# Conv chunks between attention heads, a norm taken tile by tile, and the next group's norm inside the second FFN

## The chip, the cores and the metric

The kernel runs on the 8 cores of one Trainium2 chip. Every core computes two of the 16 sequences with the same program and its own copy of the weights' stream; the cores exchange nothing. The metric is the device time of the slowest core. TensorE (PE) does the matmuls, ScalarE (ACT) the activations, VectorE (DVE) the element-wise work, GpSimd (POOL) a few rotary products and the issue of the weight transfers, SyncE (SP) the transfers of x.

## The reference, cut to what matters

One layer on x of 16 x 2048 x 1024 in float32:

```
x = x + 0.5 * swiglu(rmsnorm(x, ffn1_norm), ffn1_w_gate, ffn1_w_up, ffn1_w_down)   # D_FF 2816
proj = rmsnorm(x, mix_norm) @ w_in          # q_lat, kv_lat, k_rope, xc, gB, gC, gate logits
y_a = causal_block_attention(q, k, v) @ w_proj_attn      # 8 heads, 96-wide q and k, 64-wide v
u = gC * xc
z = conv_w[0] * up[:, :s] + conv_w[1] * up[:, 1:s + 1] + conv_w[2] * up[:, 2:s + 2]   # up: u padded by 2
y_b = (gB * z) @ w_proj_conv
merged = gates[..., :D_MODEL] * y_a + gates[..., D_MODEL:] * y_b
x = x + merged @ w_out
x = x + 0.5 * swiglu(rmsnorm(x, ffn2_norm), ffn2_w_gate, ffn2_w_up, ffn2_w_down)
```

Attention and the gated convolution both start from the same normed input and meet only in `merged`, so the order between them is free.

## The kernel before

A core walks its 4096 tokens in 8 groups of 512 (4 tiles of 128 tokens); groups 0 to 3 are one sequence, 4 to 7 the next. A group passes through these stages, one after the other on PE:

1. `ffn(xb, "f1", ...)`: `norm_to_hT` (L522) writes the normed, transposed group into `hT`; 22 gate and up pieces (L554, L558) give `actT`; 4 down pieces (L576) give 8 accumulators that DVE adds to x (L582).
2. `mixer`: `norm_to_hT` again, then the latent projections, head norms and rotary products tile by tile (L614 to L732, called m1 here), attention (L748 to L777), the transposes of its output (L784), 8 conv chunks (L805 to L826), 8 chunks of the gated merge (L838 to L864, called m4), and the output projection (L874, L877).
3. `ffn(xb, "f2", ...)`, as in 1, and the store of x.

`norm_to_hT`: DVE clears `ss` (L523), ACT squares and sums 4 tiles (L525), one `Ln` and one `Exp` on 128x4 values give the scales (L518, L520), then for each tile ACT scales it into `xn` (L531), PE transposes it (L537, 8 matmuls) into bank 6 or 7, and DVE multiplies it by the gain into `hT` (L540).

Attention of the group with index `gi` in its sequence has 4*gi + 4 key tiles for each of 8 heads. A step is one key tile: a score matmul into a rotating bank (L748), `Exp` on ACT into one of three `pt` buffers (L752), on the last 4 key tiles of a head a mask product on DVE (L756), and up to 4 value products on PE (L771) into bank 6 or 7. Scores are emitted two steps ahead (`LOOK = 2`). After a head DVE divides (L776, L777).

A conv chunk is 24 matmuls into three banks (xc, B and C). ACT copies the first bank (L809); DVE multiplies the third with it (L814), saves two columns (L816), does the three taps (L818, L822) and multiplies the second bank in (L826) to give one eighth of `convT`.

Each engine does its instructions in the order in which the Python code emits them; waits on other engines come from the `Dep` records. The six rotating banks are handed out by `psum()` in order of emission:

```
    def psum():
        i = rot["i"] % 6
        rot["i"] += 1
        return banks[i], d_bank[i]
```

Weights stream through 4 slots. `w_get` for piece i first issues pieces up to i + 3 on POOL's queue, each of which waits until PE has done with the piece that held its slot.

Of the kernel before, what the change touches and what calls it, by code (L numbers as in the profile page):

```python
# [311 lines left out]
def build_program(ng=NG, dbg=False, stop=None):  # L312
    stage = {"n": 0}

    def checkpoint(name):
# [281 lines left out]
    def mixer(xb, g):  # L597
# [199 lines left out]
        for c in range(8):  # L797
            wt, dw, F = w_get(f"conv{c}")
            wv = wt[:, 0:F].rearrange("p (k i m) -> p k i m", k=8, i=3)
            pxc, dpxc = psum()  # L800
            pgb, dpgb = psum()
            pgc, dpgc = psum()
            for (i_, pb_, dpb_) in ((0, pxc, dpxc), (1, pgb, dpgb), (2, pgc, dpgc)):
                for k in range(8):
                    op("pe", lambda e, k=k, i_=i_, pb_=pb_, wv=wv: e.matmul(pb_[:], lhsT=wv[:, k, i_, :], rhs=hT[:, k, :],  # L805
                                                                           start=(k == 0), stop=(k == 7)),
                       reads=[dw] + d_hT, writes=[dpb_], signal=(k == 7))
            b = c % 2
            op("act", lambda e, b=b, pxc=pxc: e.activation(out=xcs[b][:], in_=pxc[:], func=AF.Copy), reads=[dpxc], writes=[d_xcs[b]])  # L809
            if gi == 0:  # L810
                op("dve", lambda e, b=b: e.memset(ub[b][:, 0:2], 0.0), writes=[d_ub[b]])
            else:
                op("dve", lambda e, b=b, c=c: e.tensor_copy(out=ub[b][:, 0:2], in_=carry[:, c, :]), reads=[d_carry[c]], writes=[d_ub[b]])
            op("dve", lambda e, b=b, pgc=pgc: e.tensor_tensor(out=ub[b][:, 2:514], in0=pgc[:], in1=xcs[b][:], op=ALU.mult),  # L814
               reads=[dpgc, d_xcs[b]], writes=[d_ub[b]])
            op("dve", lambda e, b=b, c=c: e.tensor_copy(out=carry[:, c, :], in_=ub[b][:, 512:514]), reads=[d_ub[b]], writes=[d_carry[c]])  # L816
            cw0 = P_CW + c * 3
            op("dve", lambda e, b=b, cw0=cw0: e.tensor_scalar(out=zb[b][:], in0=ub[b][:, 0:512], scalar1=par[:, cw0:cw0 + 1],  # L818
                                                               scalar2=None, op0=ALU.mult),
               reads=[d_ub[b], d_par], writes=[d_zb[b]])  # L820
            for k_ in (1, 2):
                op("dve", lambda e, b=b, cw0=cw0, k_=k_: e.scalar_tensor_tensor(  # L822
                    out=zb[b][:], in0=ub[b][:, k_:k_ + 512], scalar=par[:, cw0 + k_:cw0 + k_ + 1], in1=zb[b][:],
                    op0=ALU.mult, op1=ALU.add),
                   reads=[d_ub[b], d_par, d_zb[b]], writes=[d_zb[b]])
            op("dve", lambda e, b=b, c=c, pgb=pgb: e.tensor_tensor(out=convT[:, c, :], in0=pgb[:], in1=zb[b][:], op=ALU.mult),  # L826
               reads=[dpgb, d_zb[b]], writes=[d_conv[c]])

# [142 lines left out]
```

How the kernel before makes its waits and increments, by code:

```python
    def _emit_waits(self, eng, deps):  # L112
        for semk, val in deps.items():
            if eng.known.get(semk, 0) >= val:
                continue
            for e2 in self.E.values():
                if e2.sem == semk:
                    assert val <= e2.count, f"wait on unsignaled event {semk} {val}>{e2.count}"
            eng.known[semk] = val
            h = self.sems[semk]
            eng.ops.append(lambda e, h=h, val=val: e.wait_ge(h, val))
            self.nwaits += 1
# [11 lines left out]
    def op(self, engname, fn, reads=(), writes=(), signal=True):  # L134
        eng = self.E[engname]
        reads = self._flat(reads)
        writes = self._flat(writes)
        self._emit_waits(eng, self._collect(eng, reads, writes))
        self.nops += 1
        if signal:
            eng.count += 1
            val = eng.count
            h = self.sems[eng.sem]
            eng.ops.append(lambda e, fn=fn, h=h: fn(e).then_inc(h, 1))
        else:
            val = eng.count + 1
            eng.ops.append(lambda e, fn=fn: fn(e))
# [29 lines left out]
    def final_wait(self, engname, semks):  # L177
        eng = self.E[engname]
        for semk in semks:
            h = self.sems[semk]
            v = self.dma_vals[semk]
            if v > 0:
                eng.ops.append(lambda e, h=h, v=v: e.wait_ge(h, v))
```

## Time and profile before

| what | value |
|---|---|
| median of 2 runs | 4327.84 us (4317.56 and 4338.12) |
| profiled execution: time, span of its slowest core | 4316.86 us, 4314.9 us |
| spans of the 8 cores | 4271.1 to 4314.9 us |
| mean granted TensorE clock of the cores | 0.890 to 0.894 |
| busy PE, DVE, ACT, POOL | 79%, 29%, 29%, 10% |
| mean DMA rate | 107 GB/s |

The profiled core is the slowest one. Times in its rows run from its first instruction. The granted clock is 1.00 where TensorE had 2.4 GHz and 0.50 where it had 1.2 GHz. The two sequences read alike, so each stage is read in groups 0 to 3.

### The profile page before, as it was taken

The numbers are of one execution on the slowest core, as the hardware profiler recorded it, in microseconds if no ns is written. First come the engines' busy times: TensorE is split into PE (matmuls) and PEld (weight loads), VectorE is DVE, ScalarE is ACT, GpSimd is POOL, SyncE is SP. The second block draws the span as 40 slices with busy tenths as digits, with TensorE's granted clock in tenths as the row PEclk, the third lists the DMA queues.
The fourth block names the chain that finished last, engine by engine and source line by source line (L and its number), as shares of the span: only waits on it lengthen the run. The fifth ranks groups of instructions, "written<-read, shape, count | busy, mean of one in ns | idle before, by whom it ended". The sixth has DMA issues, their size and how long they took to land.

```text
span 4314.9 us, 50838 instructions; the slowest of 8 cores (4271.1 to 4314.9 us)
## 1 busy us (share of the span) xinstructions
PE 3394.5 (79%) x17224; PEld 1614.0 (37%) x17504; DVE 1252.7 (29%) x2410; ACT 1248.6 (29%) x2211; POOL 425.8 (10%) x781
## 2 busy tenths in 40 slices
PE   7668894888948889488985788949889488894888
PEld 3333342433424334243433333424334243342434
DVE  2253113421143211423123421144211432114331
ACT  2232113421145211372123321144211442114620
POOL 1010011000110001100110100110001100011000
PEclk9879998799979999789998799978999799997999
DMA  8446892568914689126983468915689146791267
GB/s 152 81 74 107 139 173 39 86 110 160 156 24 81 106 150 163 28 45 115 151 155 66 86 111 162 156 26 95 113 156 159 23 79 111 139 156 28 49 108 142
DMA packets 93082, 459.71 MB, mean 107 GB/s; under 512 B 9760, under 2 KB 9760, under 8 KB 81568
## 3 DMA queue, kind: packets, MB, share of 16 engines
q0 software_dynamic: 84096, 422.61, 59.4%
q1 hardware_dynamic: 8736, 33.84, 2.2%
q8 instruction: 147, 2.41, 0.2%
q14 instruction: 103, 0.84, 0.1%
HBM read 862.22 MB, written 16.78 MB: 204 GB/s over the span
## 4 chain that ended last, share of the span: by engine, by line
PE 70%; ACT 10%; DVE 7%; issue 6%; DMA 5%; POOL 2%; ACTq 0%; DVEq 0%; POOLq 0%; SPq 0%
PE bank L576 15%; PE bank L554 13%; PE bank L558 12%; PE bank L805 8%; DMA wslot<-ws 5%; PE bank L874 3%; PE bank L846 3%; ACT junk L525 3%; PE bank L850 3%; PE bank L771 2%; ACT actT L752 2%; PE bank L838 2%; PE bank L748 2%; DVE hT L540 2%; PE bank L614 1%
## 5 line engine op out<-in xcount | busy, mean ns | idle before, releaser
L554 PE MATMUL bank<-hT,wslot 128*128 128x512 bf16 x2752 | 680.4, 388 | 32.7 <-DVE hT L540 30.2
L576 PE MATMUL bank<-wslot,actT 128*128 128x512 bf16 x2767 | 636.8, 392 | 63.9 <-DMA wslot<-ws 61.3
L558 PE MATMUL bank<-hT,wslot 128*128 128x512 bf16 x2753 | 660.9, 380 | 3.4
L501 POOL DMA_DIRECT2D wslot<-ws x584 | 309.7, 531 | 3204.1 <-PE bank L558 1289.1
L564 DVE TENSOR_TENSOR actT<-sg,bank 128x512 bf16<-128x512 f32 x352 | 242.1, 688 | 1016.0 <-PE bank L558 937.3
L562 ACT ACTIVATE sg<-bank 128x512 f32<-128x512 f32 x352 | 210.2, 597 | 942.5 <-PE bank L554 939.4
L576 PEld LDWEIGHTS bank<-wslot,actT 128*128 128x128 bf16 x2816 | 281.5, 100 | 419.2 <-issue 107.5
L554 PEld LDWEIGHTS bank<-hT,wslot 128*128 128x128 bf16 x2816 | 279.3, 100 | 372.2 <-issue 55.1
L558 PEld LDWEIGHTS bank<-hT,wslot 128*128 128x128 bf16 x2816 | 276.3, 98 | 336.1 <-issue 7.1
L752 ACT ACTIVATE actT<-bank,negM 128x512 bf16<-128x512 f32 (+3 forms) x640 | 349.3, 636 | 36.2 <-PE bank L771 12.4
L525 ACT ACTIVATE junk<-xres 128x1024 bf16<-128x1024 f32 x96 | 101.4, 1056 | 839.6 <-DVE ss L523 832.8
L805 PE MATMUL bank<-hT,wslot 128*128 128x512 bf16 x1504 | 337.9, 385 | 3.0 <-issue 1.8
L725 PE MATMUL bank<-identb,actT 128*96 128x128 bf16 x256 | 33.9, 314 | 349.6 <-POOL actT L595 349.6
L537 PE MATMUL bank<-identb,xn 128*128 128x128 bf16 x768 | 96.8, 305 | 254.8 <-ACT xn L531 239.8
L582 DVE SCALAR_TENSOR_TENSOR xres<-bank,xres 128x512 f32<-128x512 f32 x128 | 88.5, 692 | 613.3 <-PE bank L576 611.7
L748 PE MATMUL bank<-QT,KT 96*128 96x512 bf16 (+3 forms) x640 | 261.6, 424 | 3.5 <-ACT QT L730 3.3
L771 PE MATMUL bank<-Vc,actT 128*128 128x65 bf16 x2176 | 192.5, 209 | 65.1 <-DVE actT L756 33.8
L805 PEld LDWEIGHTS bank<-hT,wslot 128*128 128x128 bf16 x1536 | 153.0, 100 | 186.5 <-issue 13.0
L771 PEld LDWEIGHTS bank<-Vc,actT 128*128 128x128 bf16 x2176 | 128.6, 105 | 224.1 <-issue 219.2
L540 DVE TENSOR_TENSOR hT<-bank,par_sb 128x1024 bf16<-128x1024 bf16 x96 | 113.1, 1219 | 232.8 <-PE bank L537 232.4
L537 PEld LDWEIGHTS bank<-identb,xn 128*128 128x128 bf16 x768 | 74.2, 137 | 282.4 <-issue 282.4
L725 PEld LDWEIGHTS bank<-identb,actT 128*96 128x96 bf16 x256 | 27.9, 195 | 362.7 <-issue 362.7
(124 smaller groups left out, 2846.0 us busy)
## 6 DMA issues: line engine op xcount, KB each, us to landing
wslot<-ws POOLq DMA_DIRECT2D x360, 512.0 KB, 6.4
wslot<-ws POOLq DMA_DIRECT2D x64, 1408.0 KB, 19.6
wslot<-ws POOLq DMA_DIRECT2D x64, 896.0 KB, 9.3
wslot<-ws POOLq DMA_DIRECT2D x64, 768.0 KB, 8.4
xres<-x SPq DMA_DIRECT2D x8, 2048.0 KB, 9.5
wslot<-ws POOLq DMA_DIRECT2D x16, 1024.0 KB, 10.0
out<-xres SPq DMA_DIRECT2D x8, 2048.0 KB, 11.6
wslot<-ws POOLq DMA_DIRECT2D x8, 1344.0 KB, 21.6
```

Source lines behind the costliest of these rows:

```text
L501: [lambda e, s=s, off=off, F=F: e.dma_start(out=wslot[s][:, 0:F], in_=ws_d[:, off:off + F])],
L525: op("act", lambda e, tt=tt: e.activation(out=junk[:], in_=xres[xb][:, tt, :], func=AF.Square, accum_out=ss[:, tt:tt + 1]), reads=[d_x[xb] ...
L540: op("dve", lambda e, tt=tt, tv=tv: e.tensor_tensor(out=hT[:, :, tt * 128:(tt + 1) * 128], in0=tv, in1=par[:, gcol:gcol + 8, None].broadca ...
L554: op("pe", lambda e, k=k, wv=wv, bg=bg: e.matmul(bg[:], lhsT=wv[:, 0, k, :], rhs=hT[:, k, :], start=(k == 0), stop=(k == 7)), reads=[dw] + ...
L558: op("pe", lambda e, k=k, wv=wv, bu=bu: e.matmul(bu[:], lhsT=wv[:, 1, k, :], rhs=hT[:, k, :], start=(k == 0), stop=(k == 7)), reads=[dw] + ...
L562: op("act", lambda e, b=b, bg=bg: e.activation(out=sg[b][:], in_=bg[:], func=AF.Silu), reads=[dbg], writes=[d_sg[b]])
L564: op("dve", lambda e, b=b, bu=bu, c=c: e.tensor_tensor(out=actT[:, c, :], in0=sg[b][:], in1=bu[:], op=ALU.mult), reads=[d_sg[b], dbu], wri ...
L576: op("pe", lambda e, kk=kk, kc=kc, tt=tt, wv=wv, ab=ab: e.matmul(ab[:], lhsT=actT[:, kc, tt * 128:(tt + 1) * 128], rhs=wv[:, kk, :], start ...
L748: op("pe", lambda e, ps=ps, h=h, kt=kt, c0=c0, n=n: e.matmul(ps[:, 0:n], lhsT=KT[0:96, h, kt * 128:(kt + 1) * 128], rhs=QT[0:96, h, c0:512 ...
L752: op("act", lambda e, ps=ps, pb=pb, n=n: e.activation(out=pt[pb][:, 0:n], in_=ps[:, 0:n], func=AF.Exp, scale=sc, bias=negM[:]), reads=[dps ...
L771: op("pe", lambda e, j=j, jmin=jmin, pb=pb, kt=kt, h=h, Ov=Ov, last=last: e.matmul(Ov[:, j, :], lhsT=pt[pb][:, (j - jmin) * 128:(j - jmin ...
L805: op("pe", lambda e, k=k, i_=i_, pb_=pb_, wv=wv: e.matmul(pb_[:], lhsT=wv[:, k, i_, :], rhs=hT[:, k, :], start=(k == 0), stop=(k == 7)), r ...
```

## The change

It has four parts.

- The body of the conv loop becomes `conv_chunk(c)`, and attention calls `conv_chunk(h)` behind the last step of head h; the loop behind attention goes.
- `norm_to_hT` does square, `Ln`, `Exp` and scaling for one tile after the other, each on 128x1 columns with dependencies of their own; `ss` is still cleared once by DVE, at the same place in DVE's order.
- `ffn` gets `mid_hook`, called between its up and its down stage. In f2 of groups 0 to 6 the hook is `norm_to_hT` of the next group, and f1 of groups 1 to 7 no longer calls the norm.
- The output projection holds both halves of `w_out` and goes tile by tile over both halves, no longer half by half over the tiles.

```
     def norm_to_hT(xb, gcol):
-        op("dve", lambda e: e.memset(ss[:, 0:TPG], 0.0), writes=[d_ss])
-        for tt in range(TPG):
-            op("act", lambda e, tt=tt: e.activation(out=junk[:], in_=xres[xb][:, tt, :], func=AF.Square,
-                                                     accum_out=ss[:, tt:tt + 1]),
-               reads=[d_x[xb][tt]], writes=[d_junk, d_ss])
-        rsqrt_newton(rr[:, 0:TPG], d_rr, ss[:, 0:TPG], d_ss, TPG, 1.0 / D)
+        op("dve", lambda e: e.memset(ss[:, 0:TPG], 0.0), writes=d_ssc)
         for tt in range(TPG):
             b = tt % 2
...
+            c1 = slice(tt, tt + 1)
+            op("act", lambda e, tt=tt, c1=c1: e.activation(out=junk[:], in_=xres[xb][:, tt, :], func=AF.Square,
+                                                            accum_out=ss[:, c1]),
+               reads=[d_x[xb][tt]], writes=[d_junk, d_ssc[tt]])
+            op("act", lambda e, c1=c1: e.activation(out=n_ra[:, c1], in_=ss[:, c1], func=AF.Ln, scale=1.0 / D, bias=epsT[:]),
+               reads=[d_ssc[tt], d_epsT], writes=[d_rac[tt]])
+            op("act", lambda e, c1=c1: e.activation(out=rr[:, c1], in_=n_ra[:, c1], func=AF.Exp, scale=-0.5),
+               reads=[d_rac[tt]], writes=[d_rrc[tt]])
...
-    def ffn(xb, f, gcol):
-        norm_to_hT(xb, gcol)
+    def ffn(xb, f, gcol, do_norm=True, mid_hook=None):
+        if do_norm:
+            norm_to_hT(xb, gcol)
...
         checkpoint("ffnup")
+        if mid_hook is not None:
+            mid_hook()
...
-        for c in range(8):
+        def conv_chunk(c):
             wt, dw, F = w_get(f"conv{c}")
...
                    reads=[dOb, d_rec], writes=d_atok)
+                conv_chunk(h)
...
+        wo_ = []
         for hf in range(2):
-            wt, dw, F = w_get(f"wo{hf}")
-            wv = wt[:, 0:F].rearrange("p (k n) -> p k n", k=8)
-            for tt in range(TPG):
+            wt, dw, F = w_get(f"wo{hf}", hold=hf)
+            wo_.append((wt[:, 0:F].rearrange("p (k n) -> p k n", k=8), dw))
+        for tt in range(TPG):
+            for hf in range(2):
+                wv, dw = wo_[hf]
...
-            ffn(xb, "f1", P_G1)
+            ffn(xb, "f1", P_G1, do_norm=(g == 0))
...
-            ffn(xb, "f2", P_G2)
+            hook = (lambda xb=xb: norm_to_hT(1 - xb, P_G1)) if g + 1 < ng else None
+            ffn(xb, "f2", P_G2, mid_hook=hook)
```

Where the instructions move, in the order of each engine. Line numbers are those of either file: in the change score matmuls are L791, value products L814, mask products L799, conv matmuls L753, the conv chain on DVE L759 to L774.

PE, group 1, the end of one head and the start of the next, before:

```order
L748 MATMUL bank<-QT,KT 128x128
L771 MATMUL bank<-Vc,actT 128x65 x3
L748 MATMUL bank<-QT,KT 128x512
L771 MATMUL bank<-Vc,actT 128x65 x2
L748 MATMUL bank<-QT,KT 128x512
L771 MATMUL bank<-Vc,actT 128x65
L748 MATMUL bank<-QT,KT 128x512
L771 MATMUL bank<-Vc,actT 128x65 x4
```

The same place with the change:

```order
L791 MATMUL bank<-QT,KT 128x512
L814 MATMUL bank<-Vc,actT 128x65
L753 MATMUL bank<-hT,wslot 128x512 x24
L791 MATMUL bank<-QT,KT 128x512
L814 MATMUL bank<-Vc,actT 128x65 x4
L791 MATMUL bank<-QT,KT 128x512
L814 MATMUL bank<-Vc,actT 128x65 x4
L791 MATMUL bank<-QT,KT 128x512
L814 MATMUL bank<-Vc,actT 128x65 x4
L791 MATMUL bank<-QT,KT 128x384
L814 MATMUL bank<-Vc,actT 128x65 x4
L791 MATMUL bank<-QT,KT 128x256
```

Two scores of the next head stand ahead of the 24 conv matmuls, all others behind them. The fifth score behind them (the last row) takes the bank that the chunk's second product had, and waits for DVE.

DVE, group 0, from one head to the next, before:

```order
L776 RECIPROCAL rec<-bank 128x4
L777 TENSOR_TENSOR attn_tok<-bank,rec 128x4x64
L756 TENSOR_TENSOR actT<-actT,trib 128x128 x4
L776 RECIPROCAL rec<-bank 128x4
L777 TENSOR_TENSOR attn_tok<-bank,rec 128x4x64
```

The same place with the change:

```order
L820 TENSOR_TENSOR attn_tok<-bank,rec 128x4x64
L759 MEMSET ub 128x2
L762 TENSOR_TENSOR ub<-bank,actT 128x512
L764 COPY carry<-ub 128x2
L766 TENSOR_SCALAR actT<-ub,par_sb 128x512
L770 SCALAR_TENSOR_TENSOR actT<-ub,par_sb,actT 128x512 x2
L774 TENSOR_TENSOR convT<-bank,actT 128x512
L799 TENSOR_TENSOR actT<-actT,trib 128x128 x4
L819 RECIPROCAL rec<-bank 128x4
```

The whole conv chain stands ahead of the next head's mask products.

PE, the end of f2 and the start of the next group's f1, before and then with the change:

```order
L558 MATMUL bank<-hT,wslot 128x512 x8
L576 MATMUL bank<-wslot,actT 128x512 x176
L537 MATMUL bank<-identb,xn 128x128 x32
L554 MATMUL bank<-hT,wslot 128x512 x8
L558 MATMUL bank<-hT,wslot 128x512 x8
```

```order
L566 MATMUL bank<-hT,wslot 128x512 x8
L544 MATMUL bank<-identb,xn 128x128 x32
L586 MATMUL bank<-wslot,actT 128x512 x176
L562 MATMUL bank<-hT,wslot 128x512 x8
L566 MATMUL bank<-hT,wslot 128x512 x8
```

The 32 transposes of the next group's norm now stand ahead of the down matmuls.

## Rows read from the trace of the kernel before

**Rows 1.** The page: span, and the chain that ended last by engine.

```profile
span 4314.9 us, 50838 instructions; the slowest of 8 cores (4271.1 to 4314.9 us)
...
PE 70%; ACT 10%; DVE 7%; issue 6%; DMA 5%; POOL 2%; ACTq 0%; DVEq 0%; POOLq 0%; SPq 0%
```

**Rows 2.** Windows: attention of groups 0 to 3, then conv of group 0.

```profile
core 0: us, PE busy (x) PEld busy (x) DVE busy (x) ACT busy (x) POOL busy (x), PEclk, DMA share, GB/s
253.10:274.70 21.60, 16.91 (x112) 8.23 (x112) 10.41 (x47) 15.49 (x32) 0.00 (x0) 0.50 0.67 106
765.10:804.80 39.70, 34.92 (x272) 17.89 (x272) 11.84 (x47) 34.41 (x64) 0.00 (x0) 0.63 0.36 61
1290.80:1347.90 57.10, 46.58 (x432) 22.25 (x432) 11.83 (x47) 52.75 (x96) 0.00 (x0) 0.90 0.26 43
1836.90:1913.20 76.30, 63.89 (x592) 31.34 (x592) 11.89 (x47) 71.89 (x128) 0.00 (x0) 0.88 0.18 33
278.50:321.20 42.70, 42.54 (x189) 19.12 (x192) 24.20 (x49) 5.21 (x9) 3.71 (x7) 0.97 0.78 121
```

**Rows 3.** Timeline, group 0: end of f1's down stage and the mixer's norm.

```profile
start us, us, engine line op out<-in xcount [idle before <-releaser]
155.33 1.67 PE L576 MATMUL bank<-wslot,actT 128*128 128x512 bf16 x7
157.99 1.06 ACT L525 ACTIVATE junk<-xres 128x1024 bf16<-128x1024 f32 x1 [46.58 <-DVE ss L523]
162.94 1.28 ACT L518 ACT_TABLE_LOAD   x1
164.23 0.30 ACT L518 ACTIVATE n_ra<-ss,epsT 128x4 f32<-128x4 f32 x1
164.62 0.20 ACT L520 ACTIVATE rr<-n_ra 128x4 f32<-128x4 f32 x1
164.91 2.19 ACT L531 ACTIVATE xn<-xres,rr 128x1024 bf16<-128x1024 f32 x2
166.21 2.05 PE L537 MATMUL bank<-identb,xn 128*128 128x128 bf16 x16 [9.20 <-ACT xn L531]
168.72 2.12 PE L537 MATMUL bank<-identb,xn 128*128 128x128 bf16 x16 [0.46 <-DVE hT L540]
```

**Rows 4.** Timeline: end of group 0's f2, start of group 1's f1.

```profile
530.72 0.81 PE L576 MATMUL bank<-wslot,actT 128*128 128x512 bf16 x3
547.25 3.19 PE L554 MATMUL bank<-hT,wslot 128*128 128x512 bf16 x7 [1.88 <-DVE hT L540]
```

**Rows 5.** Windows: the first 2.6 us of that f1; m4's first 3.6 us.

```profile
547.20:549.80 2.60, 2.55 (x6) 0.88 (x6) 0.00 (x0) 0.00 (x0) 0.00 (x0) 0.50 0.78 192
325.40:329.00 3.60, 3.33 (x8) 1.30 (x10) 0.00 (x0) 0.00 (x0) 0.00 (x0) 0.53 1.04 163
```

**Rows 6.** Waits of PE: us in total, times, longest.

```profile
PE bank L576 <- DMA wslot<-ws: 61.3, 16, 5.1
```

**Rows 7.** Timeline, group 0: the last conv chunk, its chain on DVE, the start of m4.

```profile
319.74 1.46 PE L805 MATMUL bank<-hT,wslot 128*128 128x512 bf16 x6
321.44 0.69 DVE L814 TENSOR_TENSOR ub<-bank,actT 128x512 f32<-128x512 f32 x1 [1.31 <-PE bank L805]
324.61 0.69 DVE L826 TENSOR_TENSOR convT<-bank,actT 128x512 bf16<-128x512 f32 x1
325.44 0.51 PE L838 MATMUL bank<-convT,wslot 128*128 128x512 bf16 x1 [2.74 <-DVE convT L826]
```

**Rows 8.** Timeline, group 0: the transposes between attention and conv.

```profile
275.74 1.01 PE L784 MATMUL bank<-identb,attn_tok 128*128 128x128 bf16 x8 [1.03 <-DVE ub L811]
277.17 1.07 PE L784 MATMUL bank<-identb,attn_tok 128*128 128x128 bf16 x8 [0.41 <-ACT attnT L787]
```

**Rows 9.** Timeline, group 3: the first head of attention.

```profile
1836.95 1.44 PE L748 MATMUL bank<-QT,KT 96*128 96x512 bf16 x3 [0.41 <-ACT QT L730]
1837.63 9.22 ACT L752 ACTIVATE actT<-bank,negM 128x512 bf16<-128x512 f32 x16 [0.83 <-PE bank L748]
1846.09 0.59 DVE L756 TENSOR_TENSOR actT<-actT,trib 128x128 bf16<-128x128 bf16 x2 [0.25 <-ACT actT L752]
```

**Rows 10.** Windows: 30 us of group 2's f2, in the up stage.

```profile
1120.00:1150.00 30.00, 29.89 (x139) 13.58 (x140) 6.19 (x9) 5.08 (x9) 4.76 (x9) 1.00 0.99 155
```

More of the change, by code:

```diff
@@ L520, in rsqrt_newton @@
         op("act", lambda e: e.activation(out=dst, in_=ra, func=AF.Exp, scale=-0.5), reads=[d_nra], writes=[d_dst])
+    d_ssc = [Dep(f"ssc{i}") for i in range(TPG)]
+    d_rac = [Dep(f"rac{i}") for i in range(TPG)]
+    d_rrc = [Dep(f"rrc{i}") for i in range(TPG)]
     def norm_to_hT(xb, gcol):
-        op("dve", lambda e: e.memset(ss[:, 0:TPG], 0.0), writes=[d_ss])
-        for tt in range(TPG):
-            op("act", lambda e, tt=tt: e.activation(out=junk[:], in_=xres[xb][:, tt, :], func=AF.Square,
-                                                     accum_out=ss[:, tt:tt + 1]),
-               reads=[d_x[xb][tt]], writes=[d_junk, d_ss])
-        rsqrt_newton(rr[:, 0:TPG], d_rr, ss[:, 0:TPG], d_ss, TPG, 1.0 / D)
+        op("dve", lambda e: e.memset(ss[:, 0:TPG], 0.0), writes=d_ssc)
         for tt in range(TPG):
             b = tt % 2
-            op("act", lambda e, tt=tt, b=b: e.activation(out=xn[b][:], in_=xres[xb][:, tt, :], func=AF.Copy,
-                                                          scale=rr[:, tt:tt + 1]),
-               reads=[d_x[xb][tt], d_rr], writes=[d_xn[b]])
+            c1 = slice(tt, tt + 1)
[6 more added lines that the diff above has]
+               reads=[d_rac[tt]], writes=[d_rrc[tt]])
+            op("act", lambda e, tt=tt, b=b, c1=c1: e.activation(out=xn[b][:], in_=xres[xb][:, tt, :], func=AF.Copy,
+                                                                 scale=rr[:, c1]),
+               reads=[d_x[xb][tt], d_rrc[tt]], writes=[d_xn[b]])
             tb_, d_tb = banks[6 + b], d_bank[6 + b]
@@ L733, in mixer @@
                reads=[d_tk], writes=[d_KT[st]])
+        def conv_chunk(c):
+            wt, dw, F = w_get(f"conv{c}")
+            wv = wt[:, 0:F].rearrange("p (k i m) -> p k i m", k=8, i=3)
+            pxc, dpxc = psum()
+            pgb, dpgb = psum()
+            pgc, dpgc = psum()
+            for (i_, pb_, dpb_) in ((0, pxc, dpxc), (1, pgb, dpgb), (2, pgc, dpgc)):
+                for k in range(8):
+                    op("pe", lambda e, k=k, i_=i_, pb_=pb_, wv=wv: e.matmul(pb_[:], lhsT=wv[:, k, i_, :], rhs=hT[:, k, :],
+                                                                           start=(k == 0), stop=(k == 7)),
+                       reads=[dw] + d_hT, writes=[dpb_], signal=(k == 7))
+            b = c % 2
+            op("act", lambda e, b=b, pxc=pxc: e.activation(out=xcs[b][:], in_=pxc[:], func=AF.Copy), reads=[dpxc], writes=[d_xcs[b]])
+            if gi == 0:
+                op("dve", lambda e, b=b: e.memset(ub[b][:, 0:2], 0.0), writes=[d_ub[b]])
+            else:
+                op("dve", lambda e, b=b, c=c: e.tensor_copy(out=ub[b][:, 0:2], in_=carry[:, c, :]), reads=[d_carry[c]], writes=[d_ub[b]])
+            op("dve", lambda e, b=b, pgc=pgc: e.tensor_tensor(out=ub[b][:, 2:514], in0=pgc[:], in1=xcs[b][:], op=ALU.mult),
+               reads=[dpgc, d_xcs[b]], writes=[d_ub[b]])
+            op("dve", lambda e, b=b, c=c: e.tensor_copy(out=carry[:, c, :], in_=ub[b][:, 512:514]), reads=[d_ub[b]], writes=[d_carry[c]])
+            cw0 = P_CW + c * 3
+            op("dve", lambda e, b=b, cw0=cw0: e.tensor_scalar(out=zb[b][:], in0=ub[b][:, 0:512], scalar1=par[:, cw0:cw0 + 1],
+                                                               scalar2=None, op0=ALU.mult),
+               reads=[d_ub[b], d_par], writes=[d_zb[b]])
+            for k_ in (1, 2):
+                op("dve", lambda e, b=b, cw0=cw0, k_=k_: e.scalar_tensor_tensor(
+                    out=zb[b][:], in0=ub[b][:, k_:k_ + 512], scalar=par[:, cw0 + k_:cw0 + k_ + 1], in1=zb[b][:],
+                    op0=ALU.mult, op1=ALU.add),
+                   reads=[d_ub[b], d_par, d_zb[b]], writes=[d_zb[b]])
+            op("dve", lambda e, b=b, c=c, pgb=pgb: e.tensor_tensor(out=convT[:, c, :], in0=pgb[:], in1=zb[b][:], op=ALU.mult),
+               reads=[dpgb, d_zb[b]], writes=[d_conv[c]])
         checkpoint("m1")
@@ L796, in mixer @@
                    reads=[d_atok, d_QT, d_KT[0:TPG], d_V[0:TPG]])
-        for c in range(8):
[L798 to L827, printed above, removed]
         checkpoint("m3")
```

## The prediction, made before the result was known

> **What bounds the kernel now.** I read the page first: its chain of waits lies on PE for 70% of the span, and ACT, DVE and DMA hold the rest in pieces [rows 1]. So the time is matmuls plus the places where PE stands still, and an edit is worth what it does to those places or to PE's clock. Next I cut the trace into stages by windows and read PE's timeline at each seam. Attention is paced by ACT: the four stages have 32, 64, 96 and 128 exponentials in 21.6, 39.7, 57.1 and 76.3 us, 0.6 us a step in the long ones, and one head takes an eighth, 2.7, 5.0, 7.1 and 9.5 us. Conv is pure PE, 192 matmuls in 42.7 us, so 5.2 us a chunk at full clock. The granted clock differs: 0.50, 0.63, 0.90 and 0.88 in the attentions of groups 0 to 3, 0.97 in conv [rows 2]. Since PE keeps ACT's pace there, the low clock costs attention little; a dense stage pays in full for it.
>
> **The norm, tile by tile.** From the last down matmul (end 157.0) the first square starts 0.99 us later: it waits for DVE's clear, which stands behind the last addition to x. Then come four squares in 4.95 us (1.24 each), the table load 1.28, `Ln` 0.30 and `Exp` 0.20 (0.39 and 0.29 from start to start), and four scalings, 2.19 for two; the transposes end at 170.84, 12.85 us after the first square [rows 3]. The change leaves the clear where it is, so nothing starts earlier. Tile 0 is scaled after 1.24 + 1.28 + 0.39 + 0.29 + 1.06 = 4.3 us, and each further tile takes ACT 1.24 + 0.39 + 0.29 + 1.13 = 3.05, as three more pairs of `Ln` and `Exp` are in the line. The last scaling ends at 13.4, the last transposes at 13.4 + 0.24 + 1.03 = 14.7 us: 1.85 later than now, for 8 mixer norms, +15. Before an FFN the last product on DVE follows too (1.2): gate matmuls start at about 16.1 where now they start 547.25 - 531.53 - 0.98 = 14.7 us after the first square [rows 4], +1.35 for 9 norms, +12. Together **+27**. The table load isn't repeated: the rows show it before `Ln` alone, with `Exp` and the scalings under the same table [rows 3].
>
> **The next group's norm in f2.** Removed, 7 times, is the pause at the group's start, 547.25 - 531.53 = 15.7 us [rows 4], and the 2.6 us at clock 0.50 behind it, worth 1.3 [rows 5]: 17.0. Put in is a pause between up and down: 1.0 until the first square (DVE's clear now stands behind the last gated product instead) and 14.7 to the end of the transposes, 15.7 us, since in PE's order they stand ahead of the down matmuls. But PE already waits there for the down weights, 61.3 us in 16 stages, 3.8 each [rows 6], and that wait lies inside the new pause. I take the low clock at the start of the down stage as the same, since PE pauses ahead of it in both. 17.0 - (15.7 - 3.8) = 5.1, times 7: **-35**.
>
> **The seams around conv.** Now the last conv chain ends at 325.30, 4.1 us after conv's last matmul (321.20); PE's first m4 chunk waits 2.74 us for it, and resumes 4.24 us after that matmul [rows 7]. Behind the pause m4 has 3.6 us at 0.53, worth 1.7 [rows 5]. Between attention and conv PE does 16 transposes with 1.03, 0.41 and 0.22 us of waiting, 3.75 us in all [rows 8]. With the change the transposes follow the last chunk without the 1.03 and run while DVE does the chain. They take 1.4 (full clock) to 2.5 us, seven m4 matmuls 1.5, and 0.2 to 1.3 of the wait remains; either way 3.75 + 2.74 - 2.65 = 3.8 us are saved, and the low clock 1.7. 5.5 in 8 groups: **-44**.
>
> **Conv between the heads.** Let T be the end of a chunk's last matmul. The two scores ahead of the chunk have their exponentials done under it, the gain. But DVE's chain now stands ahead of the next head's masks until T + 4.1, and the score of that head's seventh step takes the bank that the chain reads last, so PE can issue it at T + 4.24 at the earliest [rows 7], with everything behind it.
> The Trainium skill (Perfetto Trace Analysis, Optimization Strategy) says that a gap that keeps returning can mean too little PSUM for the next tile; this rotation of six banks would be such a case, no row of before has that wait, and another bank would take it away.
> The first exponential follows its score by 0.68 us at the low clock, 0.45 at the full one; a head of 16 exponentials takes ACT 9.22; two masks take 0.59 [rows 9]. The stretch of PE from T to the next chunk is then:
> - group 0 (4 steps, all masked): 4.1 + 0.6 for two masks + 0.25 = 4.95, now 2.7;
> - group 1: seventh exponential from 4.7, the two left 0.8, mask and product 0.55: 6.05, now 5.0;
> - group 2: 4.7 + 3.2 + 0.55 = 8.45, now 7.1 (3.2 is 9.22 less ten steps of 0.6);
> - group 3: 4.7 + 5.6 + 0.55 = 10.85, now 9.5.
>
> That is 2.25 + 1.05 + 1.35 + 1.35 = 6.0 a head, with 7 such stretches a group and two sequences: **+84**, by waits alone. Each is 3 to 4 us of ACT with too little to do, so ACT's gain of 1.2 us a head is more than lost.
>
> **The clock of the chunks.** No row shows a chunk between heads. Below, its clock is conv's own and nothing is lost; above, every chunk starts low, as m4 does behind a shorter pause, and pays 1.7 for it [rows 5], 64 times 1.7 = 109, and more where the low clock returns within a chunk. I take the clock that the attention around it has now as the chance of a low start: (1 - granted clock)/0.5 is 1.00, 0.74, 0.20 and 0.24 [rows 2], sum 2.18, times 1.7, 8 chunks and 2 sequences: +59. What conv loses now, 3% of 42.7 us in 8 groups (the eight stages read alike), goes: -10. **+49**.
>
> **No cost.** The output projection has the same 64 matmuls, and its DVE additions still end before the clear that the norm waits for. Its two held slots come free up to half that stage later for f2's third and fourth pieces, and the norm behind it, some 16 us without weights, hides that. Conv weights are issued at the same places of POOL's queue and used later. SP's transfers don't move.
>
> **Sum.** 27 - 35 - 44 + 84 + 49 = +81 against the profiled execution's 4316.9: 4398. That execution lies 11 us under the median of the two runs, which are 21 us apart, so I leave it there: **4398 us, slower by 1.8%**. About 2%, 86 us, is what a measurement of this kernel can tell from no change.
>
> **Rivals.**
> - *Interleaving pays.* If DVE's chain is out of the way before the next head needs it (masks and banks free), a stretch is only 0.45 of fill, the exponentials but two, and 0.55: 1.8, 4.2, 6.6 and 9.0 instead of 2.7, 5.0, 7.1 and 9.5, so -2.7 x 14 = -38; the chunks keep the full clock (-10) and the rest stands: 4317 - 38 - 10 - 44 + 27 - 35 = 4217, faster by 2.3%. It decides at T + 1.0 in group 0 (the third step's mask) and T + 2.85 elsewhere (four exponentials behind the fill, when ACT runs dry); the chain's 4.1 us speak against it [rows 7]. For it speaks that ACT-bound and PE-bound work lie side by side now. The Trainium skill (Perfetto Trace Analysis, Optimization Strategy) advises just that: stages with different busiest engines may gain from being interleaved. Chance 0.11.
> - *The clock falls in nearly every chunk*, twice in groups 0 and 1: (2 + 2 + 1 + 1) x 1.7 x 16 = 163 in place of 59, so 4502; with one fall in each, 4448. For it: 0.50 in all of group 0's attention, and a new stall of 2 us or more in each stretch. Against: conv comes back to 1.00 soon now. Between these two, 4475, slower by 3.7%. Chance 0.20.
> - *Weights run short in f1.* The FFN's up stage runs with DMA busy for 0.99 of the time at 155 GB/s [rows 10], and the pause ahead of f1, in which the slots fill, goes. If each of 7 f1 then waits 5 to 10 us, 4433 to 4468. Against: during the pause in f2 all four down pieces land, so the next up pieces come in an idle queue. Chance 0.06.
> - *The hook hides nothing*, since the down weights come as late after the pause as without it: 7 x 3.8 = +27, 4425. Chance 0.03.
>
> The forecast has 0.60. Its own range is 4355 to 4440: 0.3 us of error in 56 stretches is 17, and half the clock term 30. It is over 2% (4403) in a little under half. So slower by over 2%: 0.26 of the forecast, 0.18 of the second rival, 0.03 of the last two, 0.47. Faster by over 2%: 0.09, the first rival without its near end. Within: 0.44. The range of 8 in 10 drops the first rival and the top of the second: from 4340 (clock term near nothing) to 4470.
>
> **What the changed profile would show.** From the start of attention to m4's undisturbed matmuls, groups 0 to 3 would take about 23, 11, 5 and 6 us longer (7 stretches, the chunks' clock, less 5.5). PE's waits would have a new row, a score on DVE's conv product, about 2 us long some 40 times, and in groups 0 and 4 value products waiting some 3 us for masks. The gap between f2's down and the next gate matmul would be under 1 us, the one between up and down near 15.7, with no row for the down weights in those seven. The mixer's norm would hold PE 1.85 us longer. I am wrong if the scores find their bank free (the first rival), if chunks hold 1.00 in groups 0 and 1, or if f1's gate matmuls wait for DMA.

## The result: slower by 5.4%, outside the range

The changed kernel takes 1.054 times as long as the kernel before (95% interval 1.0508 to 1.0572); the profiled execution took 4558.81 us against 4316.86. I had forecast 4398 us, at most 4470. Executions in which one die ran at a lower clock are left out of every comparison here; where too few were left for an interval, I say so.

The page of the changed kernel begins with its span and, in its part 4, the chain by engine:

```profile
span 4556.8 us, 51274 instructions; the slowest of 8 cores (4512.2 to 4556.8 us)
...
PE 65%; ACT 11%; DVE 9%; DMA 7%; issue 5%; POOL 2%; ACTq 0%; DVEq 0%; POOLq 0%; SPq 0%
```

Against [rows 1] DVE and DMA have grown at PE's cost. Cut into stages by PE's timeline, the 241.9 us between the two spans lie here (the forecast's terms beside them; a few us of the down stages and the output projection are in the first row):

| stage, whole program | predicted | measured |
|---|---|---|
| pauses of the norms, the seven in f2 among them | +27 | +22.8 |
| wait for the down weights, now inside f2's pause, 7 times | -27 | -27.4 |
| gate and up stages: f1 of groups 1 to 7 | -9 | +54.6 |
| gate and up stages: the other nine | 0 | +13.3 |
| m1, behind the mixer's norm | 0 | +19.8 |
| attention, conv, transposes and m4 | +89 | +158.8 |

The first two rows went as forecast, the other four did not. These are the slowest cores of the two profiles, core 0 before and core 2 after. By the middle values of all eight cores the whole is the same, +243 us, but f1 is +44, the other gate and up stages +10, m1 +13, the waits for down weights -20 and the down stages +6; the last row is +161.

**The norms.** The first norm of the mixer, ACT's timeline and then PE's:

```profile
158.99 1.06 ACT L531 ACTIVATE junk<-xres 128x1024 bf16<-128x1024 f32 x1 [46.06 <-DVE ss L527]
160.22 1.28 ACT L534 ACT_TABLE_LOAD   x1
161.51 0.29 ACT L534 ACTIVATE n_ra<-ss,epsT 128x1 f32<-128x1 f32 x1
161.90 0.20 ACT L536 ACTIVATE rr<-n_ra 128x1 f32<-128x1 f32 x1
162.19 1.15 ACT L538 ACTIVATE xn<-xres,rr 128x1024 bf16<-128x1024 f32 x1
...
163.48 1.01 PE L544 MATMUL bank<-identb,xn 128*128 128x128 bf16 x8 [5.48 <-ACT xn L538]
...
172.58 1.01 PE L544 MATMUL bank<-identb,xn 128*128 128x128 bf16 x8 [2.00 <-ACT xn L538]
```

ACT again waits for the clear of `ss` behind the last addition to x. Tile 0's transposes come earlier than in [rows 3], but the last end 173.59 - 158.99 = 14.6 us after the first square (forecast 14.7, before 12.85). That part of the sum was right.

**The norm in f2.** PE's timeline: the last transposes of group 1's norm, f2's down stage of group 0, and group 1's gate stage.

```profile
534.03 1.01 PE L544 MATMUL bank<-identb,xn 128*128 128x128 bf16 x8 [2.00 <-ACT xn L538]
534.84 40.01 PE L586 MATMUL bank<-wslot,actT 128*128 128x512 bf16 x176
574.69 1.89 PE L562 MATMUL bank<-hT,wslot 128*128 128x512 bf16 x8
```

Neither seam has a bracket: no wait for down weights, and no pause where [rows 4] has 15.7 us. But the up stage that follows takes 86.3 us. Two windows show it and, below, f1 of the same group before the change:

```profile
574.69:661.00 86.31, 77.26 (x353) 33.78 (x351) 15.12 (x22) 14.42 (x23) 11.60 (x22) 1.00 0.98 179
```

```profile
547.20:624.40 77.20, 76.84 (x343) 34.61 (x350) 14.44 (x21) 14.44 (x23) 11.12 (x21) 0.98 0.99 165
```

PE is busy for 77.3 us at a clock of 1.00, before for 76.8 us at 0.98; 9.0 us are waiting. PE's waits name what for, and they hold the two waits that I had forecast for attention as well (total, times, longest):

```profile
PE bank L814 <- DVE actT L799: 74.1, 68, 4.2
PE bank L791 <- DVE convT L774: 61.9, 28, 2.6
PE bank L562 <- DMA wslot<-ws: 52.6, 40, 4.0
PE bank L586 <- DMA wslot<-ws: 35.7, 10, 4.5
PE bank L791 <- DVE actT L799: 31.1, 14, 2.5
```

The L586 row fell from 61.3 us [rows 6]; the L562 row is new. The last row is the bank wait again, in group 1 of each sequence: DVE's masks follow the chain directly there and the profile names them, but a score reads no mask. So 28 + 14 = 42 scores wait some 2.2 us for their bank, where I had forecast some 40. DMA moves 179 GB/s in that f1, where it moved 165. What is added is x. SP's queue between f2 of group 0 and f1 of group 1, after and then before:

```profile
575.80 0.38 SPq L905 DMA_DIRECT2D out<-xres  x1
598.38 0.37 SPq L900 DMA_DIRECT2D xres<-x  x1
```

```profile
532.48 0.38 SPq L890 DMA_DIRECT2D out<-xres  x1
546.09 0.37 SPq L885 DMA_DIRECT2D xres<-x  x1
```

Before, the store of the old group and the load of the next one were issued in the pause ahead of f1, 14.8 and 1.2 us ahead of its first gate matmul at 547.25: the store landed within the pause, the load beside f1's first pieces, and no gate matmul waited for weights. Now both are issued behind f1's first gate matmul (574.69), the load behind the store's end, so 4 MB run beside f1's weights. Their time to landing, in the page's part 6, rises from 11.6 and 9.5 us to this:

```profile
xres<-x SPq DMA_DIRECT2D x8, 2048.0 KB, 24.4
...
out<-xres SPq DMA_DIRECT2D x8, 2048.0 KB, 20.7
```

**Attention and conv.** Windows of attention with conv and transposes of groups 0 to 3; then 3.6 us of m4 and 2.6 us of the gate stage behind a mixer:

```profile
257.98:355.69 97.71, 69.18 (x321) 30.66 (x322) 35.66 (x103) 21.36 (x43) 4.22 (x8) 0.77 0.49 85
807.24:915.83 108.59, 86.20 (x481) 39.27 (x482) 37.36 (x103) 41.16 (x75) 3.70 (x7) 0.78 0.45 77
1363.91:1492.46 128.55, 104.98 (x641) 49.78 (x642) 38.64 (x103) 60.87 (x107) 4.23 (x8) 0.76 0.37 65
1940.77:2080.42 139.65, 113.69 (x801) 57.32 (x802) 38.71 (x103) 80.50 (x139) 4.23 (x8) 0.83 0.34 60
355.60:359.20 3.60, 2.80 (x15) 1.20 (x13) 2.05 (x3) 0.79 (x2) 0.00 (x0) 1.00 0.70 118
440.50:443.10 2.60, 2.60 (x7) 0.95 (x8) 0.00 (x0) 0.00 (x0) 0.00 (x0) 0.50 0.03 6
```

Before, these four took 68.1, 85.7, 102.8 and 122.7 us. m4 starts at 1.00 where [rows 5] have 0.53, and takes 49.5 us instead of 53: the seam was forecast right. The stretches were forecast right in kind. Group 2, a chunk and what follows it, PE and DVE:

```profile
1387.72 7.21 PE L753 MATMUL bank<-hT,wslot 128*128 128x512 bf16 x23
...
1395.18 0.69 DVE L762 TENSOR_TENSOR ub<-bank,actT 128x512 f32<-128x512 f32 x1 [6.96 <-PE bank L791]
...
1398.38 0.69 DVE L774 TENSOR_TENSOR convT<-bank,actT 128x512 bf16<-128x512 f32 x1
...
1399.22 0.58 PE L791 MATMUL bank<-QT,KT 96*128 96x512 bf16 x1 [2.22 <-DVE convT L774]
```

The chunk ends at 1394.93, and the fifth score gets its bank 4.29 us later (forecast 4.24, from [rows 7]). In group 0 it is the masks:

```profile
286.82 6.63 PE L753 MATMUL bank<-hT,wslot 128*128 128x512 bf16 x24
...
297.83 0.27 PE L814 MATMUL bank<-Vc,actT 128*128 128x65 bf16 x2 [3.78 <-DVE actT L799]
```

What I had not seen is how much clock each such wait takes along. A chunk is 5.2 us at full clock; these are 7.2 and 6.6, and all 64 chunks take 431.4 us, where conv takes 339 in the kernel before:

```profile
L753 PE MATMUL bank<-hT,wslot 128*128 128x512 bf16 x1536 | 431.4, 449 | 0.5
```

The rest of group 2's stretch and the chunk behind it, as windows:

```profile
1399.20:1404.10 4.90, 4.54 (x34) 2.60 (x34) 0.90 (x4) 3.50 (x7) 0.00 (x0) 0.50 0.63 119
1404.15:1410.20 6.05, 6.05 (x27) 2.60 (x26) 0.68 (x3) 1.49 (x3) 0.00 (x0) 0.88 0.00 0
```

A wait of 2.22 us, and the granted clock is 0.50 from there into the next chunk.

### The profile page after: what moved, and what is told of

Same layout as the page of the kernel before. It is cut to its first block, busy times and chain, and to the rows that moved or that the text cites. A ratio compares the mean times of both kernels' runs of the same rounds, so it can differ in the third digit from the quotient of the medians.

```text
span 4556.8 us, 51274 instructions; the slowest of 8 cores (4512.2 to 4556.8 us)
## 1 busy us (share of the span) xinstructions
PE 3500.2 (77%) x17504; PEld 1645.5 (36%) x17504; DVE 1253.7 (28%) x2410; ACT 1290.6 (28%) x2355; POOL 425.4 (9%) x781
## 4 chain that ended last, share of the span: by engine, by line
PE 65%; ACT 11%; DVE 9%; DMA 7%; issue 5%; POOL 2%; ACTq 0%; DVEq 0%; POOLq 0%; SPq 0%
PE bank L586 14%; PE bank L562 11%; PE bank L566 11%; PE bank L753 9%; DMA wslot<-ws 7%; PE bank L889 3%; PE bank L862 2%; PE bank L858 2%; ACT xn L538 2%; ACT junk L531 2%; PE bank L850 2%; DVE actT L770 2%; PE bank L791 2%; ACT actT L795 2%; PE bank L624 1%
## 5 line engine op out<-in xcount | busy, mean ns | idle before, releaser
L562 PE MATMUL bank<-hT,wslot 128*128 128x512 bf16 x2816 | 682.3, 386 | 66.1 <-DMA wslot<-ws 52.6
L566 PE MATMUL bank<-hT,wslot 128*128 128x512 bf16 x2816 | 676.1, 384 | 0.0
L586 PE MATMUL bank<-wslot,actT 128*128 128x512 bf16 x2816 | 637.5, 390 | 35.7 <-DMA wslot<-ws 35.7
L753 PE MATMUL bank<-hT,wslot 128*128 128x512 bf16 x1536 | 431.4, 449 | 0.5
L562 PEld LDWEIGHTS bank<-hT,wslot 128*128 128x128 bf16 x2816 | 275.0, 99 | 417.8 <-issue 105.8
L586 PEld LDWEIGHTS bank<-wslot,actT 128*128 128x128 bf16 x2816 | 281.5, 100 | 388.9 <-issue 76.2
L566 PEld LDWEIGHTS bank<-hT,wslot 128*128 128x128 bf16 x2816 | 279.1, 99 | 343.6 <-issue 20.0
L791 PE MATMUL bank<-QT,KT 96*128 96x512 bf16 (+3 forms) x640 | 269.3, 440 | 96.2 <-DVE convT L774 61.9
L814 PE MATMUL bank<-Vc,actT 128*128 128x65 bf16 x2176 | 199.3, 216 | 100.9 <-DVE actT L799 74.1
L753 PEld LDWEIGHTS bank<-hT,wslot 128*128 128x128 bf16 x1536 | 169.0, 113 | 240.8 <-issue 121.1
L814 PEld LDWEIGHTS bank<-Vc,actT 128*128 128x128 bf16 x2176 | 144.0, 109 | 235.9 <-issue 206.4
## 6 DMA issues: line engine op xcount, KB each, us to landing
wslot<-ws POOLq DMA_DIRECT2D x64, 1408.0 KB, 20.7
xres<-x SPq DMA_DIRECT2D x8, 2048.0 KB, 24.4
out<-xres SPq DMA_DIRECT2D x8, 2048.0 KB, 20.7
```

The source lines that it names most:

```text
L562: op("pe", lambda e, k=k, wv=wv, bg=bg: e.matmul(bg[:], lhsT=wv[:, 0, k, :], rhs=hT[:, k, :], start=(k == 0), stop=(k == 7)), reads=[dw] + ...
L566: op("pe", lambda e, k=k, wv=wv, bu=bu: e.matmul(bu[:], lhsT=wv[:, 1, k, :], rhs=hT[:, k, :], start=(k == 0), stop=(k == 7)), reads=[dw] + ...
L586: op("pe", lambda e, kk=kk, kc=kc, tt=tt, wv=wv, ab=ab: e.matmul(ab[:], lhsT=actT[:, kc, tt * 128:(tt + 1) * 128], rhs=wv[:, kk, :], start ...
L791: op("pe", lambda e, ps=ps, h=h, kt=kt, c0=c0, n=n: e.matmul(ps[:, 0:n], lhsT=KT[0:96, h, kt * 128:(kt + 1) * 128], rhs=QT[0:96, h, c0:512 ...
L814: op("pe", lambda e, j=j, jmin=jmin, pb=pb, kt=kt, h=h, Ov=Ov, last=last: e.matmul(Ov[:, j, :], lhsT=pt[pb][:, (j - jmin) * 128:(j - jmin ...
```

## The experiments

First each part of the change by itself, then repairs. Ratios are to the kernel before, run beside it.

**Interleaving alone.** `conv_chunk(h)` behind each head, nothing else.

```
-        for c in range(8):
+        def conv_chunk(c):
...
+                conv_chunk(h)
```

> The kernel before with nothing but the conv chunks behind the heads of attention. Theory of the prediction: waits on DVE's conv chain (+84), the chunks' low clock (+49), less the seams (-44): +89, ratio 1.021. Theory after the result: the same three mechanisms, but each stall of PE on the chain is followed by the low clock in the next chunk in groups 0 to 2, and the stretch itself is longer for it; by the trace of the change +25, +18, +21 and +12 us in groups 0 to 3, twice: +155, ratio 1.036. If the loss of the change lay mostly elsewhere, under 1.015.

Measured: 1.0391 (1.0363 to 1.0419), granted clocks 0.872 to 0.876. Attention with conv takes 98, 108, 128 and 139 us in groups 0 to 3, as in the whole change. This is nearly three quarters of the loss.

**The hook alone**, with the norm as before.

> The kernel before with nothing but the next group's norm called between the up and the down stage of f2, as the kernel before writes the norm. Theory of the prediction: -35, ratio 0.992, f1's up stage at 77 us. Theory after the result: f1's up stage waits for weights and takes about 86 us, so that the hook loses 4 us a group: +31, ratio 1.007. In both, the pause between up and down is about 14 us in place of 4.

Measured: 1.0041 (1.0025 to 1.0057). f1's up stages take 84 to 88 us in groups 1 to 6 and 78.0 in group 7, where there is no load of x to follow the store. PE waits there for the same thing as in the whole change:

```profile
PE bank L555 <- DMA wslot<-ws: 51.4, 39, 4.0
```

**The hook with the transfers of x moved** behind the group's attention:

```
+            mixer(xb, g)
+            if g >= 1:
+                store_x(g - 1, after=d_attnT)
             if g + 1 < ng:
                 load_x(g + 1)
-            mixer(xb, g)
...
-            store_x(g)
...
+        store_x(ng - 1)
```

> As the hook alone, but the store of x of group g-1 and the load of x of group g+1 wait for the attention of group g, so that they no longer run beside f1's up stage. If these 4 MB are what makes f1's weights late: up stage of f1 back at 77 to 78 us, ratio 0.992 (-35). If the weights are late because the pause is gone in which the four slots fill: up stage at about 86 us as in the hook alone, ratio 1.007.

Measured: 0.9905 (0.9883 to 0.9926). All seven f1 up stages take 76.1 us, and the row above is gone; the gate matmuls' row on the page names no DMA:

```profile
L555 PE MATMUL bank<-hT,wslot 128*128 128x512 bf16 x2816 | 679.5, 385 | 13.5 <-DVE hT L540 13.4
```

So the prefetched norm does give what I gave it, about 1%, if nothing else lands in the place of the pause.

**The tile-wise norm alone**, with the new order of the output projection.

> The kernel before with the norm tile by tile and the output projection tile by tile, without hook and without interleaving. Theory of the prediction: 1.85 us later for m1 and 1.35 later for gate matmuls, 24 norms: +40 with f1's norms included, ratio 1.009. Theory after the result: the low clock also lasts some 2 us longer behind a norm whose transposes lie 3 us apart: +1.8 us more in each FFN's up stage and +1.5 in m1: about +70, ratio 1.016. If tile by tile pays by overlap, under 1.000.

Measured: 1.0137 (1.0119 to 1.0155), about 57 us. By the middle values of the eight cores, 41 of them are the longer pauses of 24 norms; m1 takes 678 us in all instead of 664, the gate and up stages 11 more, the down stages 9 less. In the first 14 us of the eight m1 stages the time at the low clock rises from 34 to 59 us. Why the low clock lasts longer behind four short gaps in the transposes than behind one long gap I did not separate; the runs show only that it belongs to this part.

**Interleaving, with one wait taken away.** ACT copies the chunk's second product to SBUF, so no score waits for DVE's last operation.

```
+            op("act", lambda e, b=b, pgb=pgb: e.activation(out=gbs[b][:], in_=pgb[:], func=AF.Copy), reads=[dpgb], writes=[d_gbs[b]])
...
-... in0=pgb[:], in1=zb[b][:], op=ALU.mult),
+... in0=gbs[b][:], in1=zb[b][:], op=ALU.mult),
```

> Interleaving alone, and ACT copies a chunk's second product out of its bank, so that no score waits for DVE's last conv operation. Theory (two waits on DVE's chain, the bank and the masks, make the stretches): the row of the score waiting for the conv product, 62 us, is gone; the value products that wait for masks, 74 us, stay or grow. The stretches of groups 2 and 3 shorten by 2.4 us each, those of group 1 by 0.7, and ACT's copy costs 0.6 a chunk there: -77 + 29 = -48 us, a ratio of about 1.028 where interleaving alone gave 1.039. Rival (the low clock of the chunks is the whole loss, the waits are beside it): no gain, 1.039 to 1.046 with the copies.

Measured: 4384.10 and 4376.71 us against 4313 to 4318, 1.015 (two executions, no interval). The wait of 62 us is gone; the value products' waits for masks rise from 74 to 108 us. The windows of attention with conv:

```profile
252.51:350.33 97.82, 68.63 (x315) 30.20 (x322) 35.73 (x103) 26.14 (x51) 4.23 (x8) 0.77 0.56 84
791.79:899.95 108.16, 83.89 (x473) 38.59 (x482) 36.81 (x103) 45.42 (x83) 3.70 (x7) 0.78 0.44 77
1337.94:1436.75 98.81, 84.67 (x633) 40.84 (x642) 38.78 (x103) 64.14 (x115) 4.23 (x8) 0.98 0.47 85
1873.89:1993.27 119.38, 102.14 (x793) 48.15 (x802) 38.68 (x103) 82.66 (x147) 4.22 (x8) 0.97 0.39 70
```

Groups 0 and 1, whose masks follow soon behind the chunk, are as they were. Groups 2 and 3 lose 30 and 20 us, and their clock rises from 0.76 and 0.83 in the changed kernel to 0.98 and 0.97. Waits alone were to give -48 us in all; it was twice that (attention with conv 953 to 850 us over eight groups), so the clock goes with the wait. The rival, which kept the two apart, is refuted for these groups; that group 1 gained nothing was a miss, since its masks still wait. The Trainium skill (Perfetto Trace Analysis, Optimization Strategy) reads a gap that keeps returning as a possible lack of PSUM; this run agrees, with a freed bank worth 30 us in group 2.

**Both waits taken away.** DVE does the rest of the chunk's chain only behind the next head's masks:

```
+                if h > 0:
+                    conv_tail(h - 1)
                 conv_chunk(h)
```

> The one before, and DVE does the rest of a chunk's chain (taps, last product) only behind the next head's masks. Theory (the chain ahead of the masks, and the bank): both waits are gone, the stretches fall from 5.2, 6.6, 9.4 and 11.5 us to about 2.8, 4.8, 7.2 and 9.6, 8.2 us a head position, 14 times: -115 us, a ratio near 1.012; and if the clock falls because of these waits, the chunks hold 2.4 GHz and up to 100 us more go, a ratio near 0.99. Rival (the clock falls from the attention steps' own light use of PE, not from the waits): chunks of groups 0 to 2 stay at about 7 us, and the ratio at 1.012 or above.

Measured: 4488 to 4791 us, from which no ratio can be told; the same kernel again:

> The kernel with the tail behind the masks again, since its first executions were too disturbed for an interval. Theory: attention and conv take about 63, 85, 102 and 123 us in groups 0 to 3 where interleaving alone took 98, 108, 128 and 139, and the ratio is near 0.99. Rival (waits gone, low clock in the chunks kept): 1.01.

Measured: 4262.19 and 4281.78 us against 4311.89, 0.988 and 0.993 (no interval). The windows of groups 0 to 3:

```profile
253.18:316.23 63.05, 56.17 (x321) 26.83 (x322) 36.02 (x103) 26.18 (x51) 4.23 (x8) 0.94 0.83 131
754.84:839.98 85.14, 74.39 (x481) 34.73 (x482) 38.02 (x103) 45.53 (x83) 3.70 (x7) 0.92 0.55 98
1277.44:1379.05 101.61, 89.13 (x641) 41.40 (x642) 38.05 (x103) 64.14 (x115) 4.22 (x8) 0.95 0.46 83
1816.61:1938.70 122.09, 106.93 (x801) 48.89 (x802) 38.01 (x103) 82.69 (x147) 4.22 (x8) 0.94 0.38 69
```

Groups 0 and 1 fall from 98 and 108 us to 63 and 85, and their clock rises from 0.77 and 0.78 in the changed kernel to over 0.9. Worked out from such windows, 2 (1 - granted clock) of each, the time at the low clock in all eight groups falls from about 400 us in the changed kernel to about 90, and 48 of the 64 chunks take 5.3 us, where 11 did. Both waits are DVE's chain, and most of the low clock of the chunks goes with them.

**Conv spread over the steps.** The kernel before, with 6, 3, 2 or 1.5 conv matmuls behind every score, scores in three banks of their own, DVE's chain two operations a step, and in groups 0 to 2 ACT's copy of the second product as above:

```
+            quota = (si + 1) * 192 // len(steps)
+            while conv_done < quota:
+                next(conv_it)
+                conv_done += 1
+            for _ in range(2):
+                if dve_q:
+                    dve_q.pop(0)()
```

> The kernel before, with the conv matmuls spread over the attention steps: 6, 3, 2 and 1.5 of them behind each step's score in groups 0 to 3, scores in three banks of their own, conv in the other three, the conv chain on DVE two operations a step. Theory (attention leaves PE idle for ACT, and only whole chunks, with the waits that they bring, keep interleaving from using it): attention and conv together fall by 19, 23, 27 and 34 us in groups 0 to 3, twice: -206 us, a ratio near 0.952, and a granted clock above 0.89. Rival (ACT's exponentials and PE's order set the pace whatever the order, or the low clock doubles each conv matmul): 1.00 or above.

Measured: 0.9525 (0.9508 to 0.9542). Windows of groups 0 and 3:

```profile
253.65:307.97 54.32, 51.93 (x321) 25.61 (x322) 36.05 (x104) 27.68 (x51) 4.23 (x8) 0.96 0.99 153
1759.02:1855.05 96.03, 86.91 (x800) 45.85 (x800) 38.15 (x104) 81.13 (x139) 4.23 (x8) 0.98 0.58 88
```

PE is busy for 52 of 54 us at 0.96, where attention alone had 0.50 [rows 2]. The same matmuls are interleaved here as in whole chunks. But the banks are split, ACT copies and DVE's chain comes in pieces as well, so how much of the gain is the finer grain's own is not shown. The Trainium skill (Perfetto Trace Analysis, Optimization Strategy) says that stages with different busiest engines may gain from interleaving: whole chunks with their two waits speak against it (1.039), chunks without them (0.988 and 0.993) and spread matmuls (0.9525) for it.

**The tile-wise norm with an early clear.** The clear of `ss` moves to the end of the norm before.

```
-        op("dve", lambda e: e.memset(ss[:, 0:TPG], 0.0), writes=d_ssc)
         for tt in range(TPG):
...
                reads=[d_tb, d_par], writes=[d_hT[tt]])
+        op("dve", lambda e: e.memset(ss[:, 0:TPG], 0.0), writes=d_ssc)
```

> The tile-wise norm alone, with DVE's clear of the sums moved to the end of the norm before, so that each tile's square can start when that tile's last addition to x ends. Theory (the tile-wise norm loses because it still starts behind the last addition): squares, logarithms and scalings of the first three tiles run beside the output projection and the down stage's additions; the pauses fall from 15.6 and 17.1 us to about 8 to 10 ahead of the mixer and f2, and to 5 or 6 ahead of f1, in all -130 to -200 us against the tile-wise norm alone at 1.0137: a ratio of 0.965 to 0.985. Rival (all tiles of x end together, since the additions of the down stage come in an order that finishes the tiles at its end, or ACT is held by other work): no gain, 1.01 or above.

Measured: 0.9682 (0.9661 to 0.9703). The timeline ahead of the mixer:

```profile
151.25 0.69 DVE L592 SCALAR_TENSOR_TENSOR xres<-bank,xres 128x512 f32<-128x512 f32 x1 [11.25 <-PE bank L586]
152.04 1.06 ACT L530 ACTIVATE junk<-xres 128x1024 bf16<-128x1024 f32 x1 [39.07 <-DVE xres L592]
...
158.04 0.61 PE L543 MATMUL bank<-identb,xn 128*128 128x128 bf16 x8
158.20 1.15 ACT L537 ACTIVATE xn<-xres,rr 128x1024 bf16<-128x1024 f32 x1
158.38 0.69 DVE L592 SCALAR_TENSOR_TENSOR xres<-bank,xres 128x512 f32<-128x512 f32 x1 [1.68 <-PE bank L586]
```

The first square runs 6 us before the last addition to x, and the first transposes follow the down matmuls without a pause. From the last down matmul to m1's first it is 8.2 us instead of 15.4. One instruction, a clear at the wrong place, had kept the tile-wise norm from being a pipeline. The shorter pause has its price in f1, as with the hook: the up stages of groups 1 to 6 take 79 to 82 us here, that of group 7 takes 78, and gate matmuls wait 14.5 us in all for weights.

**The whole change with the late transfers only.**

> The whole change, with the store and the load of x issued only when the attention of the group is done. Theory (the hook's gain is eaten by the two transfers of x that now run beside f1's weights): f1's up stages fall from 85 to 87 us to 77 or 78, seven or eight times 9: -60 to -70 us, a ratio of about 1.039 where the change has 1.054. Rival (f1's weights are late because the pause ahead of f1, in which its slots filled, is gone): f1's up stages stay over 83 us, and the ratio at 1.05.

Measured: 4502.98 against 4311.89 us, 1.044 (one execution of each, no interval), and seven f1 up stages of 76.1 us: 65 us less in the gate and up stages, of which some 10 come back elsewhere. The rival is refuted.

**The whole change with all three repairs.**

> The whole change with three repairs: the second conv product copied out by ACT and the rest of DVE's chain behind the next head's masks, the late store and load of x, and DVE's clear of the sums moved to the end of the norm before. Theory (these three places are where the change loses): -115 to -204 us in attention, -66 in f1, -7 us in each of 16 pauses ahead of the mixer and of f2 (-115): 4170 to 4260 us, a ratio of 0.966 to 0.987. Rival (interleaving whole chunks loses by the low clock, whatever the waits): attention keeps at least 60 us over the kernel before, and the ratio is 1.00 or above.

Measured: 4140.01 to 4148.48 us in four executions against 4311.89, 0.961, and 740 us for attention with conv instead of 945. The two waits (-205) and the transfers (-56, the run above) are more than the 242 us of the loss; the early clear comes on top. The rival is refuted.

**The best parts together**: conv spread over the steps, early clear, late transfers, no hook.

> Three of the ideas as single experiments have them, together: conv spread over the attention steps (0.9525 alone), the tile-wise norm with the clear moved (0.968 alone), the store and load of x late. If the gains lie in different stages they add: 1 - 0.0475 - 0.032 = 0.92, and f1's up stages lose the 2 to 5 us that they gained in the second, another -20 to -30 us: a ratio of 0.91 to 0.92. If they meet in the same time (DVE's queue, the clock, the weights), 0.93 to 0.95.

Measured: 3961.06 and 3970.59 us against 4311.89, 0.92 (no interval). The gains add.

## Why the prediction was wrong

- **"SP's transfers don't move" failed.** I followed every queue that the change names and took the one that it doesn't as still. The store and the load hang on f2's end, and the pause that I removed was theirs: seven f1 gave +54.6 us where I had -9. The f1 rival had this price (5 to 10 us each, 4433 to 4468) at a chance of 0.06, but another cause, the slots that fill in the pause; runs with late transfers have no pause either, and no wait. So the hook's -35 became about +26 (54.6 - 27.4 and 1.4 of the pause); the run of the hook alone cost 18 us (1.0041).
- **The clock term took the wrong cause.** I read the chance of a low start from the attention around a chunk before the change: 0.20 and 0.24 in groups 2 and 3. Measured chunks take 7.3, 7.1, 6.8 and 5.8 us, so 2.1, 1.9, 1.6 and 0.6 over 5.2: 16 x 6.2 = 99 where I had 59, and against conv as it was +92 where I had +49. The second rival's near end, one fall in each chunk, was 109. What brings most of the clock down is the wait that the change itself makes, and that wait was in my sum; the second rival named it, but the forecast priced it once as time and not again as clock.
- **The stretches were sized a little too short.** From the end of a chunk's last matmul they take 4.9, 6.2, 9.1 and 11.3 us against 4.95, 6.05, 8.45 and 10.85, 1.2 x 14 = 17 us over the +84, and the first heads, which I took as an eighth of attention, 8 us more; that this is the low clock is likely, but no run separates it. The mechanism, the bank at 4.24 us and the masks, was right, and the repaired kernels show that it carries the loss: without both waits attention, conv and transposes take 740 us, before 759, with the change 945.
- **Nothing was set aside for the clock behind the norm:** +33 us in m1 and in the other gate stages, +23 by the middle of the eight cores. I costed the tile-wise norm by its length alone (right to 4 us).
- **Right:** the norms' pauses, the end of the wait for down weights, the seams around conv (5.3 us a group, m4 alone 28 us in all), and that the output projection's new order costs nothing that the runs show.

Of 161 us missed, 64 are f1, some 68 chunks, stretches and first heads, 33 the clock behind the norm; the norms' pauses give 4 back. Two rivals and one omission came true together, which no single one of my cases held.

## What to carry to other kernels

When a pause is to be removed, list what runs in it, on the DMA queues too, and say where that goes. When two phases are interleaved on an engine that works in order, look for the first instruction behind the inserted block that needs another engine's result or bank; a wait of 2 to 4 us there cost its own length and about as much again in clock. A copy that frees the bank cut a loss of 3.9% to 1.5%, the rest of the chain behind the masks made it a gain of about 1%, and matmuls spread over the steps, with their own banks, a gain of 5%. A loop made tile-wise is only a pipeline when the shared first instruction (here a clear) has moved too.

## What the runs showed of the hardware

- A wait of 2.22 us on PE was followed by 4.9 us at a granted clock of 0.50, and the next chunk began low as well (0.88 over 6 us); freeing one bank brought attention with conv of that group from 0.74 (interleaving alone) to 0.98.
- A 2 MB store and a 2 MB load of x beside the weight stream landed in 20.7 and 24.4 us instead of 11.6 and 9.5, and f1's matmuls lost 9 us, though DMA moved more (179 against 165 GB/s). The store alone cost f1 2 us (78.0 against 76.1, group 7 of the hook alone). Behind attention the load took 27.7 us, and no gate matmul waited for weights.
- ACT's table load took 1.28 us, once in each of the 24 norms, also where `Ln` and `Exp` alternate four times.
